# Hybrid decoder layer on eight cores: order of the softmax scaling, of the S5 gate's matmuls and of the last gate rows

**Trace summary.** One profiled execution on the slowest core, in us unless ns is written; L12 is line 12 of the kernel. 1 busy time (PEld: TensorE's weight loads), 2 busy tenths in 40 slices (PEclk: granted clock), 3 DMA queues, 4 the chain that ended last, 5 costly groups with the idle time before them and its releaser, 6 DMA issues.

```text
span 435.0 us, 6689 instructions; the slowest of 8 cores (426.1 to 435.0 us)
## 1 busy us (share of the span) xinstructions
PE 384.9 (88%) x2690; PEld 214.8 (49%) x2690; DVE 212.4 (49%) x500; ACT 165.2 (38%) x309; POOL 53.4 (12%) x69
## 2 busy tenths in 40 slices
PE   0648869999797999999999999979997799999994
PEld 0434636686576766767643444434433333334531
DVE  0751639599439999998015242050322300344641
ACT  3763641550246033141257516572121302434730
POOL 2000034150020022840041000000400000000000
PEclk9979998999698999999999999989999599999998
DMA  7999990599452278861799999963999999999601
GB/s 204 293 309 278 267 323 10 194 210 184 187 192 99 98 241 307 316 266 56 235 314 311 373 329 331 334 287 123 302 333 350 336 323 327 344 350 357 281 1 24
DMA packets 29039, 108.74 MB, mean 250 GB/s; under 512 B 2560, under 2 KB 10896, under 8 KB 22352
## 3 DMA queue, kind: packets, MB, share of 16 engines
q1 hardware_dynamic: 27504, 104.62, 72.2%
q0 software_dynamic: 1360, 3.54, 3.4%
q10 hardware_dynamic: 144, 0.15, 0.1%
HBM read 106.73 MB, written 1.57 MB: 249 GB/s over the span
## 4 chain that ended last, share of the span: by engine, by line
PE 73%; DVE 9%; DMA 7%; ACT 4%; SPq 3%; issue 2%; DVEq 0%; ACTq 0%
PE bank L1564 70%; DMA wgate_sb<-wgate 4%; DMA ring<-panels 3%; SPq L518 2%; PE bank L2135 1%; DVE ring_r L502 1%; PE bank L2060 1%; ACT r_tmp L967 1%; SPq L511 1%; PE bank L1698 1%; SPq L534 0%; DVE r_ph L1061 0%; DVE r_tmp L1056 0%; ACT gemv L691 0%; ACT r_ph L691 0%
## 5 line engine op out<-in xcount | busy, mean ns | idle before, releaser
L1564 PE MATMUL bank<-h_hi_r,highs_r 128*128 128x512 f32 x80 | 34.9, 436 | 7.6 <-issue 5.0
L1539 DVE SCALAR_TENSOR_TENSOR r_tmp<-r_u,cols_sb,r_tmp 128x64 f32<-128x64 f32 x88 | 20.8, 281 | 28.7 <-ACT r_tmp L1026 27.2
L1564 PE MATMUL bank<-r,r_kv 128*32 128x256 f32 (+3 forms) x320 | 33.0, 414 | 0.6 <-ACT r_kv L691 0.6
L1564 PE MATMUL bank<-h_lo_r,highs_r 128*128 128x512 f32 x80 | 32.7, 409 | 0.0
L1564 PE MATMUL bank<-h_hi_r,ring_r 128*128 128x512 f32 x72 | 29.8, 414 | 0.0
L1564 PE MATMUL bank<-ring_r,h_hi_r 128*128 128x512 f32 (+1 forms) x68 | 26.3, 386 | 0.0
L691 ACT ACTIVATE r_ph<-bank 128x512 f32<-128x512 f32 (+2 forms) x21 | 10.4, 520 | 37.3 <-PE bank L1564 36.8
L1564 PEld LDWEIGHTS bank<-h_hi_r,highs_r 128*128 128x128 f32 x80 | 16.1, 202 | 16.5 <-issue 13.4
L1564 PE MATMUL bank<-ring,r_s 128*32 128x256 f32 (+2 forms) x160 | 24.0, 467 | 0.0
L1564 PEld LDWEIGHTS bank<-r,r_kv 128*32 128x32 f32 (+2 forms) x320 | 14.9, 120 | 18.2 <-issue 14.5
L691 ACT ACTIVATE gemv<-bank 128x512 f32<-128x512 f32 x12 | 7.1, 593 | 41.0 <-PE bank L1564 41.0
(11 more groups left out here) (359 smaller groups left out, 736.1 us busy)
## 6 DMA issues: line engine op xcount, KB each, us to landing
ring<-panels SPq DMA_DIRECT2D x40, 1024.0 KB, 13.4
r<-panels SPq DMA_DIRECT2D x23, 1024.0 KB, 17.7
highs<-panels SPq DMA_DIRECT2D x9, 1024.0 KB, 15.5
h_hi<-panels SPq DMA_DIRECT2D x8, 1024.0 KB, 17.2
h_lo<-panels SPq DMA_DIRECT2D x8, 1024.0 KB, 15.1
ring<-panels SPq DMA_DIRECT2D x8, 512.0 KB, 12.0
r<-panels SPq DMA_DIRECT2D x8, 512.0 KB, 11.4
r<-x SPq DMA_DIRECT2D x4, 512.0 KB, 9.1
```

Of the source, the lines that this page charges most:

```text
L1539: stt(cb[:, j % 2, r, q], uT[:, j % 2, r, q, 2 - back:2 - back + OWN], col("conv_w", (2 - back) * 2 * NF + ch), cb[:, j % 2, r, q], ALU.mu ...
L1564: ins = pe.matmul(dst, w, moving, start=start, stop=stop, **kw)
```

**Starting point.**

| what | value |
|---|---|
| time, median of 3 (lowest to highest) | 453.87 us (451.01 to 471.72) |
| the profiled execution's own time; its slowest core's span | 436.78 us; 435.0 us |
| spans of the cores | 426.1 to 435.0 us |
| TensorE busy | 384.9 us, 88% of the span |
| VectorE, ScalarE busy | 212.4 us (49%), 165.2 us (38%) |
| mean granted TensorE clock, slowest core | 0.958 of full speed |
| chain that ended last, TensorE's share | 73% |
| granted clock 286 to 298 us; 288 to 292; 292 to 296 | 0.86; 0.68; 0.90 |
| granted clock 335 to 340 us; 340 to 345; 345 to 350 | 0.72; 0.50; 0.76 |
| DMA busy share 276 to 286 us; 292 to 300; 310 to 400 | 1.00; 0.01 or less; near 1.00 |

**Task.**

```python
proj = h @ w_in                                   # h: rmsnorm and adaLN of x, (1, 512, 1024)
y_a = dsa_attention(aq, ak, av, iq, ik, iw)       # 8 heads of 64, softmax over 128 keys chosen by top-k
y_b = s5_mixer(s5u, ...)                          # g = gelu(y); ga, gb = split(g @ w_glu); ga * sigmoid(gb)
y_c = gla_mixer(gq, gk, gv, gr, glr, ...)         # per-head rmsnorm(o) * silu(r)
branch = einsum('btie,ied->btid', stack([y_a, y_b, y_c]), w_branch)
merged = sum(sigmoid(gl) * branch)                # over the three branches
x = x + gate * rmsnorm(merged @ w_out)
h = rmsnorm(x) * (1 + scale) + shift              # the ConvFFN's adaLN
x = x + ffn_gate * rmsnorm(conv_ffn(h))           # 1024 -> 5632, causal conv, gelu gate, 2816 -> 1024
```

**Change tried.** Three orders change; no operation is added or dropped. VectorE takes both minima of a pair, then the GLA and S5 parts, and then scales the same pair, where it scaled a head two behind and alternated. TensorE does the first half of the S5 gate ahead of the third round's values and turns, the second half at the old place. The last gate rows are spread between the two norms' sums and copied by ScalarE there; VectorE waits for the copy only at the end.

```diff
@@ scalar
             gates_copy(0, grow_mix, BW)
             gates_copy(1, grow_h, HW)
-            gates_copy(2, grow_ffn, BW)
             acc_copy(ACC["mT"], m_own.rearrange("p q c t -> p (q c t)"))
...
             squares(20, x1, x1_h)
+            gates_copy(2, grow_ffn, BW)
             root(20, 1, 2)
@@ vector
-            filler = {1: "gatt", 2: "kv", 3: "skip", 4: "fmod", 5: "sum", 6: "norm", 7: "gates"}
+            filler = {0: ("gatt",), 1: ("kv", "skip"), 2: ("fmod", "sum"), 3: ("norm", "gates")}
...
-            for h in range(HA):
-                n = s_use(h)
-                side_read(dve, n)
-                if h >= 2:
-                    dve.wait_ge(p_ready, h - 1)
-                dve.tensor_tensor_reduce(logit[:, h % 2], side(n)[:, :], mb, -(DH ** -0.5), 3.0e38,
-                                         ALU.add, ALU.min, amax[:, h:h + 1]).then_inc(side_out[n % 3], 1)
-                if h >= 2:
-                    scaled(h - 2)
-                if h in filler:
-                    gla(filler[h])
-            scaled(HA - 2)
-            scaled(HA - 1)
+            for pair in range(HA // 2):
+                for h in (2 * pair, 2 * pair + 1):
+                    n = s_use(h)
+                    side_read(dve, n)
+                    if h >= 2:
+                        dve.wait_ge(p_ready, h - 1)
+                    dve.tensor_tensor_reduce(logit[:, h % 2], side(n)[:, :], mb, -(DH ** -0.5), 3.0e38,
+                                             ALU.add, ALU.min, amax[:, h:h + 1]).then_inc(side_out[n % 3], 1)
+                for part in filler.get(pair, ()):
+                    gla(part)
+                for h in (2 * pair, 2 * pair + 1):
+                    scaled(h)
...
             dve.wait_ge(xown_here, 96)
-            slow_copied(dve, SLOW["gates"] + 2)
+            slow_copied(dve, SLOW["gates"] + 1)
...
             n = ACC["down"]
+            slow_copied(dve, SLOW["gates"] + 2)
             tt_(ytmp, acc(n)[:, :], grow_ffn, ALU.mult).then_inc(acc_out[n % 4], 1)
@@ tensor
-                elif part == "glu":
+                elif part in ("glu0", "glu1"):
                     pe.wait_ge(g_ready, NB)
-                    for c in range(2):
-                        n = ACC["glu"] + c
-                        acc_free(n)
-                        for k in range(NB):
+                    c = int(part[3])
+                    n = ACC["glu"] + c
+                    acc_free(n)
+                    for k in range(NB):
...
-            first_filler = {0: ("gl0a", "rows7", "kt"), 1: ("kv", "gl1a"), 2: ("o", "gl2a")}
-            filler = {0: ("gl0b", "f7", "gatt"), 1: ("gl1b",), 2: ("gl2b",), 3: ("glu", "oT"), 4: ("branch0",)}
+            first_filler = {0: ("gl0a", "rows7", "kt"), 1: ("kv", "gl1a"), 2: ("o", "gl2a"), 3: ("glu0",)}
+            filler = {0: ("gl0b", "f7", "gatt"), 1: ("gl1b",), 2: ("gl2b",), 3: ("glu1", "oT"), 4: ("branch0",)}
...
                 gate_rows(at - 1)
                 branch(at)
-            gate_rows(NBR - 1)
...
             sums(SIDE["norm"], 32, 2, 2)
+            gate_rows(2)
             sums(SIDE["norm"] + 1, 20, 2, 4)
```

More of the change, by code:

```diff
@@ L1990, in gla @@
                                    skip_group_check=True)
-                elif part == "glu":
+                elif part in ("glu0", "glu1"):
                     pe.wait_ge(g_ready, NB)
-                    for c in range(2):
-                        n = ACC["glu"] + c
-                        acc_free(n)
-                        for k in range(NB):
-                            late_here(pe, ("glu", k // 2))
-                            mm(acc(n)[:, :], gT[:, k], late_blocks(("glu", k // 2), k % 2)[:, c], k == 0, k == NB - 1,
-                               acc_done if k == NB - 1 else late_used if c and k == 1 else None)
+                    c = int(part[3])
+                    n = ACC["glu"] + c
+                    acc_free(n)
+                    for k in range(NB):
+                        late_here(pe, ("glu", k // 2))
+                        mm(acc(n)[:, :], gT[:, k], late_blocks(("glu", k // 2), k % 2)[:, c], k == 0, k == NB - 1,
+                           acc_done if k == NB - 1 else late_used if c and k == 1 else None)
                 elif part == "oT":
```

**Estimate beforehand.** TensorE was taken to set the pace. Waits 3.2 us plus slow matmuls 1.7 less a copy wait of 0.4 gave 4.5; with 0.3 to 0.5 from the gate rows, in all 5 us of 453.87, so 449 us, range 431 to 455.

**After the run.** New time over old: 0.9894, so faster.

| what | before | after |
|---|---|---|
| ratio of the times, after to before | | 0.9894, 95% interval 0.9864 to 0.9924 |
| median of all runs (lowest to highest) | 453.87 us (432.24 to 471.72), 13 runs | 429.15 us (427.24 to 466.0), 11 runs |
| the profiled execution's time; span of its slowest core | 436.78 us; 435.0 us | 429.65 us; 427.9 us |
| TensorE busy, slowest core | 384.9 us (88%) | 383.2 us (90%) |

The kernel became 1.1% faster. The medians of the table can't be set against each other, since in ten of the thirteen runs of before and only two of the eleven of after some cores ran for longer at a lower granted clock, so the ratio, here and in the experiments, is taken from the other runs alone. Applied to the 453.87 us from which the prediction started, it gives 449.1 us.

A forecast was written before the change was run, and what follows sets the result against it.

The forecast's parts named there:

- The waits: Attention loop: TensorE's waits of 0.45 and 2.77 us for heads 4 and 5's scaled rows go, the whole 3.2 us.
- The clock: S5 gate's first eight matmuls behind the gap: without it they cost 3.4 us instead of 5.1, another 1.7 us.
- A wait for ScalarE's copy ahead of branch 0: Branch 0 may wait some 0.4 us for ScalarE to copy the turned GLA output, counted against the gain.
- while TensorE still has the first half of the S5 gate to do: Attention loop: both scaled rows should be ready while TensorE is still busy with the half gate; 3.2 us of waits removed.
- rows ready near 283 us: Attention loop: with the pair scaled right behind its minima and the reduction, both rows should be ready near 283.
- the sum of 4.5 us: Attention stretch: 3.2 us of waits and 1.7 us of slow matmuls, less 0.4 us for ScalarE's copy.
- The gate rows: Ahead of the output projection: 1.07 us of TensorE moved into a 3.02 us wait; the halo leaves 0.3 to 0.5 us gained.
- The other side: Scaled rows queue behind VectorE work, a wait moves, the clock halves over some 10 us: 463 us; slower by over 2%, 0.04.
- The level: Whole kernel: 5 us off 453.87 gives 449 us; range 431 to 455 to hold both levels less the 5 us.

The follow-up runs named there:

- the scaling alone: The kernel before with only VectorE's new order, each pair scaled behind its own minima, S5 gate and gate rows unmoved: 431.72 us median against 436.97, ratio 0.9897.

**Why the prediction was right, and where it misread the parts.**

**Main cause.** TensorE set the pace, and before the change it waited 0.45 and 2.77 us in the attention loop for the scaled rows of heads 4 and 5, counted from 0. That of head 5 was scaled only behind the minimum of head 7, which itself stood behind a GLA part. These waits are gone, and so is the low clock that followed them; the stretch from the last pair's logits to the turn of the S5 output fell from 24.07 to 19.70 us on all eight cores. With VectorE's new order as the only edit it fell to 18.94 us, and the kernel's time to 0.9897 (0.9861 to 0.9932) of before, against 0.9894 (0.9864 to 0.9924) for the full change. Of the 5.13 us between 24.07 and 18.94, 3.4 are the waits, measured by starts on TensorE, and 1.7 the slow matmuls behind them.

**The waits, forecast as 3.2 us removed.** Right. After the change both rows are scaled by 281.28 us on the core shown and their turns start at 286.66, with no wait.

**The clock, forecast as 1.7 us.** Right. The S5 gate's first eight matmuls took 5.1 us behind the gap, with the granted clock at 0.50 between 289.5 and 292.5 us, and eight such matmuls took 3.4 us at the same place when VectorE's order alone had removed the gap. That the gap was the reason was only argued in the prediction; it was shown by a kernel that filled the gap with eight useless matmuls. It did 3.6 us more work on TensorE in this stretch and finished it in 22.56 us instead of 24.07, with the clock at 1.00, though the DMA engines were as busy ahead of the gate as before. That was a single run, but all its eight cores gave 22.56 or 22.57 us. The Trainium skill, "TensorE: Matmul & The Clock Gate", Part 1, says that the throttled clock is the default and that activity on the matmul array releases it. These traces agree: 0.50 followed the idle stretch, and 1.00 came back after TensorE had been busy again.

**A wait for ScalarE's copy ahead of branch 0, forecast as 0.4 us.** It came, 0.49 us. The prediction booked it against the whole change. It belongs to the split of the S5 gate alone: with VectorE's order changed and the gate left whole there is no such wait, with the gate split and VectorE's order left there is one of 0.51 us.

**The step that was misread: "while TensorE still has the first half of the S5 gate to do".** The prediction took the half gate as part of what removes the wait. It isn't needed: by the new order the rows are ready before TensorE is done with the logits and the values in front of their turns, and TensorE waited for nothing with the gate left whole. The prediction's own figure, rows ready near 283 us, said as much, since in the kernel before TensorE came to these turns at 284.67 (285.12 less its wait of 0.45) without any half gate. Split alone, the gate does cover the wait (19.70 us), so either part is enough; put together they don't add up, and the second costs 0.76 us (19.70 against 18.94). Some 0.5 us of it is the wait for the copy, since the half gate pushes the turns of heads 4 and 5 back, and the last pair's exponentials may only overwrite what has been turned. The rest is in the seams: eight gate matmuls take 3.63 us by starts when they stand by themselves behind the logits and 3.43 when they follow the turns. That the sum of 4.5 us came so near to the measured 4.38 is partly luck: by starts the waits gave 3.44 us, 0.2 more than forecast, and the clock 1.70; the wait for the copy took 0.56, and the seams took 0.20 that stood in no term. By the table, VectorE's order and the moved gate rows without the split would take 5.5 us off (5.13 and 0.37), an estimate; that kernel was not run.

**The gate rows, forecast as 0.3 to 0.5 us of their 1.07.** Right, 0.37 us. What hid behind them came to light: TensorE waits 0.42 us for the halo of the merged sum, then 0.56 us at the start of the output projection, as before. Moved alone they gave a ratio of 0.9993 (0.9961 to 1.0024), nothing that the times can show.

**The other side, a wait that moves and a clock that falls behind it.** It didn't happen. VectorE had the room: after its reductions it scaled both rows within 1.3 us and then still waited 0.83 us for the next logits.

**The level.** The forecast was 449 us from a median of 453.87 us over three runs; the kernel before also ran at 432.24 to 434.11 us later on. The step of 5 us was right (the ratio gives 449.1 us from that start), yet the median of the changed kernel's eleven runs was 429.15 us, below the 431 us at which the range ended. The profiled execution, 436.78 us, was the better level to start from; less 5 us it gives 431.8. So the size of the step was forecast, and the absolute time was not.

**What to carry to other kernels.**

Where a wait of the pacing engine has two remedies, an earlier producer and later demand, cost each by itself before doing both: the second may find nothing left to remove and still delay what hangs on the step that it pushes back. Price an idle gap on TensorE at its length plus what the matmuls behind it lose at half the clock, if the granted clock shows that they do; here 3.2 us of waiting (3.4 by starts) and 1.7 us of slow matmuls made 5.1, while the wait of 0.49 us ahead of branch 0 left the clock at 1.00. An operation moved off the path gives back only what the next wait leaves: look for what became ready while it ran.

**What the runs showed of the hardware that was not expected.**

The fall of the clock behind the gap had the same price on all cores of the kernel before, 1.7 us (the stretch lies within 0.02 us on eight cores), while the moment at which the clock came back behind the norms, where TensorE idles several times, differed from core to core. The kernel after, core 2 and core 7, the first matmuls of the FFN:

```profile
329.29 3.33 PE L1564 MATMUL bank<-highs,r_kv 128*64 128x512 f32 x8 [0.89 <-ACT r_kv L991]
332.43 1.90 PE L1564 MATMUL bank<-h_hi,r_kv 128*64 128x512 f32 x8
334.26 1.07 PE L1564 MATMUL bank<-highs,r_kv 128*32 128x256 f32 x16
```

```profile
334.14 3.68 PE L1564 MATMUL bank<-highs,r_kv 128*64 128x512 f32 x8 [0.89 <-ACT r_kv L991]
337.58 3.20 PE L1564 MATMUL bank<-h_hi,r_kv 128*64 128x512 f32 x8
340.71 1.07 PE L1564 MATMUL bank<-highs,r_kv 128*32 128x256 f32 x16
```

The same sixteen matmuls take 4.97 us by starts on one core and 6.57 on the other, with the same wait of 0.89 us ahead. The granted clock was back at 1.00 by 333 us on core 2, and still at 0.50 between 338 and 340 us on core 7. The stretch to the last norm's sum spreads over 90.3 to 92.0 us in three of the six kernels; between these two cores it differs by 1.69 us, of which these sixteen matmuls are 1.60. A difference of a microsecond between single executions of this kernel can be this and no effect of an edit.

Once up, the clock held: between 350 and 410 us of the kernel before, TensorE was busy without a break on all eight cores, each at a granted clock of 1.00.

A table load on ScalarE took 1.28 us, and the exponential began 1.30 us after the load did (283.38 to 284.68 with the scaling alone). The Trainium skill, "ScalarE: Activation LUTs", section "What ACT_TABLE_LOAD costs", has 1283 ns for the load, which agrees, and 1380 ns of drain beside it. In this place, where the load follows right behind an activation that ended at 283.37, no drain shows, and the measurement decides.
